# Softmax weights divided by their sums on GpSimd, no constant matmuls in the last lot, fillers dealt to later slots

## The diff under test

Three things are changed. The two multiplications by the reciprocal sums go from VectorE to GpSimd in both layers; VectorE keeps the reciprocal and signals `parts_ready`, GpSimd signals `p_ready`. The 18 constant matmuls of each layer's last lot are left out. In layer 0's attention the fillers are dealt anew: `mla_queries` stands ahead of the transposes, the last `swa_queries` part goes from step 2 to step 3 and `swa_values(1)` from step 3 to step 4. Besides, several semaphores are merged (`glog_ready` and `gap_ready` into `logs_ready`, `gexp_ready` and `gapexp_ready` into `powers_ready`, `ss_sum` into `ss_act`, `u0_ready` and `u1_ready` into `tokens_scaled`), with the counts of their waits changed to suit; only one of those is shown.

```diff
                 q.used(ins, g, e)
                 if e == 0 and g == 0:
                     pe_turn_weights(pe, q, it)
-                if g and e < LOT - 1:
-                    keep_warm(6, bank[1])
...
+            def shared(l, heads):
+
+                for n in range(heads):
+                    j = n % 6
+                    pool.wait_ge(sem("parts_ready"), 2 * HEADS * l + n + 1)
+                    nc.gpsimd.tensor_scalar(wts[:, j, 0:T], wts[:, j, 0:T], nm[:, j, 6:7], None, ALU.mult)
+                    nc.gpsimd.tensor_scalar(wts[:, j, T:BLK], wts[:, j, T:BLK], nm[:, j, 7:8], None, ALU.mult)\
+                      .then_inc(sem("p_ready"), 1)
+
+            shared(0, 2 * HEADS)
             pool.wait_ge(sem("experts_added"), 1)
             pool.wait_ge(sem("rows_skewed1"), 16)
             spread(1)
+            shared(1, HEADS)
...
-                    if l == 0 and i == 4:
+                    if l == 0 and i == 5:
                         swa_values(1)
...
                     if l == 0 and n >= HEADS:
                         step(dve, V.tensor_tensor(nm[:, j, 2:4], nm[:, j, 2:4], nm[:, j, 4:6], ALU.add))
-                    step(dve, V.reciprocal(nm[:, j, 6:8], nm[:, j, 2:4]))
-                    V.tensor_scalar(wts[:, j, 0:T], wts[:, j, 0:T], nm[:, j, 6:7], None, ALU.mult)
-                    V.tensor_scalar(wts[:, j, T:BLK], wts[:, j, T:BLK], nm[:, j, 7:8], None, ALU.mult)\
-                     .then_inc(sem("p_ready"), 1)
+                    V.reciprocal(nm[:, j, 6:8], nm[:, j, 2:4]).then_inc(sem("parts_ready"), 1)
...
-                        if i == 3:
+                        if i == 4:
                             swa_queries(1)
...
                     for pair in range(HEADS):
                         if starts(l, pair) == i:
                             logits(pair)
+                    if l == 0 and i < 3:
+                        mla_queries(i + 1)
                     for pair in range(HEADS):
                         if starts(l, pair) + 2 == i:
                             turned_weights(pair)
@@ -1694,12 +1702,12 @@
                         if ends(l, pair) == i:
                             weighted(pair)
                     if l == 0:
-                        if i < 3:
-                            mla_queries(i + 1)
-                            swa_queries((i + 1) // 2, (i + 1) % 2)
-                        if i == 2:
+                        if i in (0, 1, 3):
+                            j = min(i + 1, 3)
+                            swa_queries(j // 2, j % 2)
+                        if i == 3:
                             slot_freed(("in", 0, 1))
-                        if i == 3:
+                        if i == 4:
                             swa_values(1)
                             slot_freed(("in", 0, 2))
...
-                for tt in range(TT):
-                    pe.wait_ge(sem(f"u{tt}_ready"), l + 1)
+                pe.wait_ge(sem("tokens_scaled"), TT * (l + 1))
```

More of the change, by code:

```diff
@@ L567, in route @@
             step(dve, V.tensor_reduce(col(0), G, AX.X, ALU.max))
-            V.tensor_tensor(rt[:, 1, :, 0:NG], G, wide(col(0), NG), ALU.subtract).then_inc(sem("glog_ready"), 1)
+            V.tensor_tensor(rt[:, 1, :, 0:NG], G, wide(col(0), NG), ALU.subtract).then_inc(sem("logs_ready"), 1)
             def first_max(x_, top, order, n_, tmp, mark):
@@ L591, in route @@
             V.tensor_tensor(mem[:, :, :], rt[:, 6, :, :], rt[:, 7, :, :], ALU.add).then_inc(sem("members"), 1)
-            V.tensor_tensor(st[:, 10:12], col(3), col(2), ALU.subtract).then_inc(sem("gap_ready"), 1)
+            V.tensor_tensor(st[:, 10:12], col(3), col(2), ALU.subtract).then_inc(sem("logs_ready"), 1)
             def marked(dst, i, values):
@@ L604, in route @@
             step(dve, ins)
-            dve.wait_ge(sem("gexp_ready"), l + 1)
+            dve.wait_ge(sem("powers_ready"), 2 * l + 1)
             step(dve, V.tensor_reduce(col(4), rt[:, 1, :, 0:NG], AX.X, ALU.add))
-            dve.wait_ge(sem("gapexp_ready"), l + 1)
+            dve.wait_ge(sem("powers_ready"), 2 * l + 2)
             step(dve, V.scalar_tensor_tensor(out=col(5), in0=st[:, 12:14], scalar=1.0, in1=col(4),
@@ L1073, in mix_norm @@
                         B.release(ins, ("uT", i // 2, "mix", 2 * tt + 1))
-                act.wait_ge(sem("ss_act"), 3 * (i // 2) + 1)
+                act.wait_ge(sem("ss_act"), 4 * (i // 2) + 1)
                 deviations(i)
@@ L1094, in ffn_norm @@
                 squares(i, 1, 1, st[:, 7:8]).then_inc(sem("ss_act"), 1)
-                act.wait_ge(sem("ss_act"), 3 * l + 3)
-                nc.scalar.activation(st[:, 1:2], st[:, 7:8], ACT.Identity, bias=st[:, 1:2]).then_inc(sem("ss_sum"), 1)
-                act.wait_ge(sem("ss_sum"), l + 1)
+                act.wait_ge(sem("ss_act"), 4 * l + 3)
+                nc.scalar.activation(st[:, 1:2], st[:, 7:8], ACT.Identity, bias=st[:, 1:2]).then_inc(sem("ss_act"), 1)
+                act.wait_ge(sem("ss_act"), 4 * l + 4)
                 nc.scalar.activation(st[:, 2:4], st[:, 0:2], ACT.Sqrt, bias=st[:, 8:9],
@@ L1104, in ffn_norm @@
                                          scale=st[:, 4 + tt:5 + tt])\
-                      .then_inc(sem(f"u{tt}_ready"), 1)
+                      .then_inc(sem("tokens_scaled"), 1)
             def swa_values(tt):
@@ L1175, in _ @@
                 ffn_norm(2 * l + 1)
-                act.wait_ge(sem("glog_ready"), l + 1)
+                act.wait_ge(sem("logs_ready"), 2 * l + 1)
                 nc.scalar.activation(rt[:, 1, :, 0:GROUPS], rt[:, 1, :, 0:GROUPS], ACT.Exp)\
-                  .then_inc(sem("gexp_ready"), 1)
-                act.wait_ge(sem("gap_ready"), l + 1)
-                nc.scalar.activation(st[:, 12:14], st[:, 10:12], ACT.Exp).then_inc(sem("gapexp_ready"), 1)
+                  .then_inc(sem("powers_ready"), 1)
+                act.wait_ge(sem("logs_ready"), 2 * l + 2)
+                nc.scalar.activation(st[:, 12:14], st[:, 10:12], ACT.Exp).then_inc(sem("powers_ready"), 1)
                 act_lots(act, main[l], LOTS * l, range(LOTS - 2))
```

## What the kernel has to compute

```python
for layer in range(2):
    u = rms_norm(h, norm_mix[layer])
    h = h + mixer(u)       # layer 0: 8 MLA heads and 8 sliding-window heads with sinks
                           # layer 1: 8 block-sparse heads and 8 stick-breaking heads
    u = rms_norm(h, norm_ffn[layer])
    h = h + hier_moe(u)    # 32 experts: silu(x @ w_gate) * (x @ w_up) * combine @ w_down
out = rms_norm(h, norm_final)

# softmax heads (24 of the 32):
s = where(valid, q @ k.T * scale + bias, NEG_INF)
p = softmax(concat([s, sink]))[..., :-1]
o = p @ v
```

## Baseline

| what | us |
|---|---|
| time, median of 3 runs (705.52 to 706.7) | 706.01 |
| profiled execution: its time / its span | 706.38 / 704.5 |
| TensorE matmuls busy | 627.0 (89%) |
| VectorE / ScalarE / GpSimd busy | 257.8 / 129.1 / 13.8 |
| share of the chain that ended last: TensorE / DMA / its issue queue / VectorE | 68% / 16% / 9% / 4% |
| constant matmuls (line 738), 128 records over the whole kernel | 30.2 |
| blocks of them in layer 0's last lot start at | 308.82, 313.46, 318.10 |
| the transposes at the start of layer 1 follow layer 0's experts at | 334.93 |

### Its profile

The page is one execution under the profiler, slowest core; times in us unless marked ns, Lnnn a source line. Parts: engine busy times, 40 slices in busy tenths (PEclk is TensorE's granted clock), DMA queues, the critical chain, the costliest instruction groups (busy, mean ns, idle before and its releaser), DMA issues.

```text
span 704.5 us, 8649 instructions
## 1 busy us (share of the span) xinstructions
PE 627.0 (89%) x3470; PEld 331.8 (47%) x3470; DVE 257.8 (37%) x748; ACT 129.1 (18%) x304; POOL 13.8 (2%) x16
## 2 busy tenths in 40 slices
PE   8999899999994967898999999999999886695994
PEld 6887547333331313343875875456443332231442
DVE  2546725444421304122201525427434440422304
ACT  2045514200000000012103423313200000000012
POOL 1320000000000000000000000000000000000000
PEclk9999999999997989799999999999999997988998
DMA  9997069899999999999984123288899999999992
GB/s 335 426 376 254 40 274 423 329 422 419 421 421 422 420 421 421 419 411 391 412 316 196 42 85 139 95 357 359 366 420 422 421 421 421 422 421 417 420 382 95
DMA packets 38850, 240.76 MB, mean 342 GB/s; under 512 B 4144, under 2 KB 8736, under 8 KB 13584
## 3 DMA queue, kind: packets, MB, share of 16 engines
q1 hardware_dynamic: 36480, 233.04, 81.1%
q0 software_dynamic: 1792, 6.62, 2.6%
q10 hardware_dynamic: 528, 0.44, 0.2%
HBM read 239.01 MB, written 4.51 MB: 346 GB/s over the span
## 4 chain that ended last, share of the span: by engine, by line
PE 68%; DMA 16%; SPq 9%; DVE 4%; issue 1%; ACT 1%; DVEq 0%; ACTq 0%
PE bank L1456 31%; PE bank L741 30%; DMA ring<-in_up 15%; SPq L915 7%; PE bank L738 2%; SPq L921 1%; PE bank L765 1%; PE bank L1467 1%; DMA h<-in_x 1%; PE bank L1647 1%; DVE h L731 0%; PE bank L858 0%; PE bank L1649 0%; PE bank L1648 0%; DVE ring L1332 0%
## 5 line engine op out<-in xcount | busy, mean ns | idle before, releaser
L741 PE MATMUL bank<-ring,uT 128*32 128x512 f32 x1024 | 129.1, 656 | 52.4 <-DMA ring<-in_up 52.4
L741 PEld LDWEIGHTS bank<-ring,uT 128*32 128x32 f32 x1024 | 35.3, 119 | 138.2 <-issue 136.7
L1456 PE MATMUL bank<-uT,ring 128*128 128x256 f32 x400 | 89.7, 381 | 0.1
L1456 PEld LDWEIGHTS bank<-uT,ring 128*128 128x128 f32 x400 | 75.0, 190 | 11.7 <-issue 1.2
L709 DVE TENSOR_TENSOR silhs<-silhs,bank 128x256 f32<-128x256 f32 x16 | 6.7, 422 | 193.8 <-ACT silhs L539 193.8
L741 PE MATMUL bank<-uT,wT 128*128 128x512 f32 (+1 forms) x136 | 63.1, 588 | 0.2
L741 PE MATMUL bank<-u,sel 128*128 128x512 f32 x128 | 59.1, 605 | 1.3 <-DVE sel L664 1.3
L741 PE MATMUL bank<-ring,hT 128*32 128x512 f32 (+1 forms) x544 | 58.7, 570 | 1.0 <-DVE hT L713 1.0
L1456 PE MATMUL bank<-ring,u 128*128 128x512 f32 x128 | 57.8, 600 | 0.0
L731 DVE TENSOR_TENSOR h<-h,bank 128x512 f32<-128x512 f32 (+1 forms) x68 | 44.6, 656 | 17.7 <-PE bank L741 17.6
L539 ACT ACTIVATE silhs<-bank 128x256 f32<-128x256 f32 x16 | 6.1, 384 | 214.5 <-PE bank L741 214.4
(11 more groups left out here) (163 smaller groups left out, 563.8 us busy)
## 6 DMA issues: line engine op xcount, KB each, us to landing
ring<-in_gate SPq DMA_DIRECT2D x64, 1024.0 KB, 24.0
ring<-in_up SPq DMA_DIRECT2D x64, 1024.0 KB, 26.1
ring<-in_down SPq DMA_DIRECT2D x56, 1024.0 KB, 20.7
ring<-in_stream SPq DMA_DIRECT2D x12, 2048.0 KB, 21.3
ring<-in_down SPq DMA_DIRECT2D x8, 512.0 KB, 20.3
ring<-in_down SPq DMA_DIRECT2D x16, 256.0 KB, 7.4
bias_rows<-short_rows POOLq DMA_DIRECT2D x2, 1536.0 KB, 27.7
ring<-bias_rows POOLq DMA_DIRECT2D x2, 1024.0 KB, 16.1
```

The costliest lines, as they stand in the source:

```text
L741: return nc.tensor.matmul(o, lhsT, rhs, start=start, stop=stop, **kw)
L1456: return carry(nc.tensor.matmul(o, lhsT, rhs, start=start, stop=stop, **kw))
```

## Forecast, written ahead of the run

Each layer's end was taken as set by the experts' weight DMA and TensorE finishing close together, layer 0's attention steps by VectorE; 706 - 10 (last lots) - 2 (attention) = 694 us, range 688.5 to 700.0.

## Timing with the edit

The kernel now needs 0.75% less time.

The changed kernel takes 700.76 us (median of 5 runs, 699.65 to 702.59), the kernel before 706.45 us beside it (5 runs, 705.52 to 707.69). The ratio is 0.9925, with a 95% interval of 0.9903 to 0.9947: faster, by about half of what was forecast. The profiled execution took 700.76 us with a span of 699.0 us, 5.5 us less than the 704.5 us before.

The account below looks back on a forecast made before the run.

Parts of the forecast that it names:

- The direction, and where it comes from: Whole kernel: faster, chance 0.92; 10 us from the last lots' constant matmuls, 2 us from layer 0's attention.
- When the last weights are there: End of layer 1: last quarter of the down weights landed by about 688.5, used at 693.30, so about 5 us earlier.
- the first term: Last lots of both layers: leaving out the constant matmuls gives back about 5 us each, 10 us from a removal of 17.
- the second term: Layer 0's attention after the fillers: VectorE bounds; without its multiplications 0.6 to 0.7 us less a step, 2 us over three.
- it keeps up: Attention: GpSimd does the moved multiplications in an estimated 0.85 us a head, under 2 us a pair, fast enough.
- the next bound: Layer 0's attention: ScalarE, busy 2.98 us of a 3.60 us step, bounds the steps once VectorE's multiplications are gone.
- The fillers and semaphores count for nothing: Moved fillers and semaphores: they count for about nothing in the time.
- Layer 1's attention gives nothing: Layer 1's attention: softmax steps wait for TensorE's projections, so nothing comes of the change there.
- The rival, a falling clock: Ends of both layers: idle TensorE lowers the clock, 9 us of matmuls double, about 712 us; slower had chance 0.06.

## Afterwards

### Why the prediction was half right

**The direction, and where it comes from: right.** The forecast was 694 us, 10 us from the constant matmuls of the last lots and 2 us from the attention. The kernel came to 700.8 us. The main cause of what was measured is the constant matmuls: with them alone left out the kernel took 702.5 us against 707.3, ratio 0.9931, and the whole change has 0.9925. The stages of the experts became 3.76 and 3.17 us shorter in the profiled executions. The blocks were on TensorE's path, 8.4 us a layer from start to start. What was not given back went mostly into waits for the weights. In layer 1 these were 2.52 and 0.68 us, and the last lot began 2.0 us later behind the stage's start than before, as TensorE had waited longer for weights in the lots ahead (26.9 us against 25.7) and had run some matmuls more slowly. In layer 0 they were 0.70 and 3.05 us, and 1.4 us went into the last lot's fourth and last expert, which ran at a lowered clock.

**When the last weights are there: the step that failed in the first term, by its size.** The prediction read the landing of the last quarter of the down weights off the DMA's rate, which falls from 327 GB/s to 113 behind 688 us, as about 688.5. TensorE used that quarter at 693.30, and so it read 5 us of slack a layer. (The down weights of the last lot come in columns: a half, the third quarter, the last quarter, each in four loads.) The rate doesn't show a landing; the trace of the kernel before has it for each load. These lines of its timeline are the issue of the fourth load of the third quarter, that of the last quarter, and TensorE's piece with the half and the third quarter:

```profile
677.97 0.61 SPq L904 DMA_DIRECT2D ring<-in_down  x1
...
682.53 1.23 SPq L907 DMA_DIRECT2D ring<-in_down  x1
...
688.67 2.79 PE L741 MATMUL bank<-ring,hT 128*32 128x512 f32 x32 [0.52 <-DVE hT L713]
```

and the time from issue to landing of these two loads (the last figure, us):

```profile
ring<-in_down SPq DMA_DIRECT2D x1, 256.0 KB, 9.3
...
ring<-in_down SPq DMA_DIRECT2D x1, 256.0 KB, 7.3
```

So the last quarter landed at 689.8, 1.3 us later than the prediction read, and its slack was 3.5 us. The third quarter, which the prediction did not look at, landed at 687.3. Its records are the second half of the piece of 32 and begin about 1.7 us into it, at 690.4: 3.1 us of slack, the smaller of the two. Layer 1's stage became 3.17 us shorter in the changed kernel, and 3.16 us with one constant block kept. In both of these TensorE waits last for the third quarter, and it lands where it did before: 200.1 to 200.2 us behind the start of the stage, in all three. For layer 0 the same reading gives 3.65 us (issued at 315.33, landed 9.2 us later, used at about 328.2), where the changed kernel gave 3.76 and the one with a block kept 3.23. That the landings set the end is shown by taking bytes away: with 0.98 MB less to load per layer ahead of the down weights, and the same work on TensorE, the third quarter came at 197.4 and 198.3 us behind the stages' starts and the stages ended 2.45 and 1.84 us sooner, at 695.9 us for the kernel. The same trace would have given the smaller number, had the prediction taken each landing from its load and asked how much work follows it.

**The attention: the step that failed in the second term.** The forecast was 2 us less, since VectorE bounds the steps, GpSimd's time was estimated at 0.85 us a head from an operation of 2,048 elements (4.53 us), and "it keeps up". A head cost GpSimd 1.52 us, a pair 3.05 us, more than ScalarE's 2.98, which was to be the next bound. That price is the term that failed. From the two sizes, 922 ns for 256 elements and 601 ns for 128, the cost works out at 2.5 ns an element and some 280 ns for each instruction; the estimate had 2.2 ns and no fixed part, and there are two instructions a head. GpSimd was not busy throughout (12.83 of 16 us from 64 to 80 us with the divisions alone moved), but its time stands between the exponentials and the transposes, and the transposes waited for it. With the divisions alone moved the kernel took 709.3 us against 707.3, ratio 1.0032 (1.0013 to 1.0051). With the multiplications of 128 elements back on VectorE the kernel took 699.0 us (ratio 0.9901, 0.9878 to 0.9925), and the pipeline of layer 0's attention, from the second pair's logits to the third block of the output projection, took 41.5 us instead of 42.4 at the same clock. Even so it was only 0.3 us under that of before (41.9), so the 2 us weren't there: the forecast counted three steps at 0.6 to 0.7 us with no filler in them, but the change moves a filler into the first of them, and in the other two TensorE then waited 1.15 and 0.56 us for ScalarE's copies.

The rows here have VectorE 2.6 times as fast as GpSimd for the multiplication of 256 elements (353 against 922 ns) and 2.1 times for 128 (280 against 601 ns). The Trainium skill, in "GPSIMD Engine Reference", section 8, "Key points", has VectorE about twice as fast for elementwise work. The trace agrees for 128 elements and has more for 256. So the move adds more time on GpSimd than it takes from VectorE, and here the added time was waited for: with the divisions alone moved, TensorE waited 2.7 us for GpSimd and 1.1 us for ScalarE between 66 and 80 us, where before it waited 3.0 us in all.

**The fillers and semaphores count for nothing: right within what the times can tell.** With the fillers alone dealt anew the ratio was 1.0009 (0.9983 to 1.0035), and that stretch of the attention's pipeline took 42.5 us in the one profile, 0.6 more than before. The parts don't add up: with the divisions on GpSimd it took 43.2 us with the fillers as before and 42.4 with the new order, so there the order took some of the loss back. These are single executions.

**Layer 1's attention gives nothing: right.** 152.11 us before, 152.28 after.

**The rival, a falling clock: wrong as the main story, right as a part.** It was to eat the 10 us and cost 4 more on either layer, 712 us in all. It cost something in single places. In layer 0 of the changed kernel the fourth expert took 3.31 us instead of 1.92 after a wait of 3.05 us for its weights. In the attention, after two waits of 0.9 us for GpSimd, sixteen records took 2.83 us instead of 1.72. In layer 1 of the kernel without blocks the stretch from the fourth expert to the end of the stage took 16.24 us, against 14.89 with one block kept. In layer 0 of the changed kernel most of it was hidden: the third quarter landed at 325.2 us (issued at 316.00, 9.2 us to landing), TensorE came to it at about 325.7, and so of the 1.4 us of slow matmuls only some 0.5 us lengthened the stage, by this estimate. The Trainium skill, "TensorE: Matmul & The Clock Gate", section "Why this matters for your kernels", warns of idle gaps between bursts of matmuls. The traces here agree in that the clock fell behind such gaps. The same page of the Trainium skill, section "What's actually happening", calls the number of slow matmuls at a kernel's start run-variable. Here the cost of a gap in the middle of a kernel varied too, from 1.72 to 2.83 us for the same sixteen records behind the same two waits. That the block in the wait makes the kernel faster was not settled: 700.2 against 702.5 us, with overlapping intervals.

### What to carry to other kernels

At the end of a stream of loads, take each landing from the load's own record, its issue plus its time to landing, and not from where the DMA's rate falls: here that was 1.3 us apart. Then ask of every load what stands behind it, not of the last one alone: the end is the largest of landing plus remaining chain, and the next to last load may be the tighter one, here by 0.4 us. When a moved operation is priced from another size, take the fixed cost of an instruction separately, and compare the new engine's time for a whole step with the next bound, not with the old one. Constant matmuls that are longer than the wait they stand in are paid for; one that fitted inside the wait cost nothing that could be measured (ratio 0.9913 against 0.9931 without it).

### What the hardware showed that was not expected

- The same wait may or may not lower TensorE's clock. Before the fourth expert it was 3.05 us in layer 0 of the changed kernel, and the 16 records behind it took 3.31 us; with the blocks alone left out it was 3.06 us in layer 0, and they took 1.92 us; in layer 1 of that run, 3.17 us, and they took 3.64 us. With waits of 2.47 to 2.67 us (three cases) they took 1.92 us. In the two cases where the clock fell TensorE had also waited for the third expert's weights, 0.70 and 1.31 us; in the others it had not. Six cases don't make a rule.
- GpSimd's multiplication of 256 elements took 922 ns on average with the 128-element one behind it, and 977 ns in the kernel where VectorE did the short half. Whether that is the two engines in each other's way was not tried.
- DMA moves 420 GB/s through the expert stage, and less at its very end: 354 GB/s from 682 to 684 us and 338 from 684 to 686 in the kernel before, at a DMA share of 1.05 to 1.10. There the last loads are cut into pieces of 256 KB; the cause was not tested.
- The DMA's rate is a poor clock for a landing. In the kernel before it had fallen to 113 GB/s from 688 to 690 us, yet the last quarter's last load landed at 689.8. From issue to landing that load of 256 KB took 7.2 to 7.5 us in six of the kernels here, and the last load of the third quarter 9.1 to 9.4 us.
